# RWKV-7 scan: matrices in two layouts, products over four PE quarters, the inverse as compact 32x32 blocks

## The chip, the cores and the metric

The kernel runs on one core of a Trainium2 chip. The metric is the device time of one execution in microseconds.

## The reference, cut to what matters

The program is one layer of a hybrid encoder: SEQ 512, D_MODEL 1024, batch 1, float32. The changed part is the RWKV-7 scan, 16 heads of 64, once forward and once backward:

```python
def wkv7_scan(r, w, k, v, kk, a, reverse):
    ...
    def step(state, inp):
        r_t, w_t, k_t, v_t, kk_t, a_t = inp
        s_kk = jnp.einsum('bhvk,bhk->bhv', state, kk_t)
        new = (state * w_t[:, :, None, :]
               - s_kk[..., None] * (kk_t * a_t)[:, :, None, :]
               + v_t[..., None] * k_t[:, :, None, :])
        read = state if reverse else new
        return new, jnp.einsum('bhvk,bhk->bhv', read, r_t)
    _, ys = lax.scan(step, jnp.zeros((B, H, N, N), jnp.float32), xs, reverse=reverse)
```

The decay w and the rate a come from low-rank products through tanh and sigmoid; the sum of both directions is normalized by head, gets a bonus term and a gate. Around the scan stand adaLN modulation, one input projection, a Conformer convolution, a merge with an output projection, a mixture of 64 experts (top 8) and a last LayerNorm.

## The kernel before

The program is a row of stages, one function each: constants, modulation_and_norm (which also builds the scan's masks, scan_masks), projections_and_conv, rwkv (the scan), mix_and_route, moe, last_norm. Each stage has one instruction stream per engine, written out by hand, and semaphores between them.

The scan cuts the 512 steps into NCH = 8 chunks of C = 64. A job J is a pair of heads p and a direction d (p, d = divmod(J, 2)), 16 jobs. Channels lie on partitions: head 0 of the pair on 0 to 63, head 1 on 64 to 127. For each chunk and head a triangular 64x64 matrix is inverted by doubling: at each of LEVELS = 6 levels j the tile Tt is transposed (T, copied to Tn by ACT), multiplied by the rate matrix in RB (U, masked by DVE), and U by Tt (V, subtracted from Tt by DVE). At the last level only blocks of 32x32 are multiplied (by_block). The inverse is then applied (AC), and AC to the reading matrices (PR). base(J, n) adds up what does not depend on the state, and state (Z, n = 1 to 7) goes from chunk to chunk: PE multiplies by Sb, ACT scales the result to the next Sb (next_state).

by_head makes each product of two matmuls, one on the rows of each head, written to the same partitions. An f32 matmul appears in the trace as two passes (a weight load and a MATMUL each). All are recorded at the helper's line L1160.

PE's order is written by hand. Between the steps of job J the table FILL puts work of other jobs: Z of J-1, the transposes TV, TQ, TK, TB and the values MV of J, the grams GB and GK of J+1, the low-rank products ZW and ZA of J+2, the 128-wide sums SS, MEAN, VAR, BO and the gate G. The key ("A", "B" or "C" and the level) is the place: behind T, V or U. The engines ACT and DVE walk the same table. Results go through five PSUM banks in turn (BankUses): the semaphores full and free of a bank say that a product is there, and that it was read. Each 64x64 product of a job comes in two halves X of four chunks, one bank each. The states have two banks (sbank) and the output one (ybank).

ACT also computes, at the end of job J, the exponentials of the cumulated decays of job J+2 (exps: eE, eL for even jobs, GC, eN), which POOL multiplies into the keys QRI and KB (keys), and at step 1 of an even job the squares of the next pair. DVE runs the cumulative sum (scan, L1475), reciprocals in quarters (L1463, L1468) and the merge with the convolution branch. SP loads the inputs of a pair, its low-rank weights wst, and the gate's gst.

Of the kernel before, what the change touches and what calls it, by code (L numbers as in the profile page):

```python
# [92 lines left out]
MASKS = {"mlow": (LEVELS, C), "mup": (LEVELS, C), "mg": (2, 2, C), "eye": (C,), "sum64": (P,), "mean64": (P,), "cmask": (T,)}  # L93


def scan_masks(nc, g, ch, mlow, mup, mg):
# [37 lines left out]
    for name, wide in (("mlow", mlow[:]), ("mup", mup[:]), ("mg", mg[:].rearrange("p d n c -> p (d n) c"))):  # L134
        narrow = g[name][:] if name != "mg" else g[name][:].rearrange("p d n c -> p (d n) c")
        ch(nc.gpsimd.tensor_tensor(narrow, wide[:, :, 0:C], wide[:, :, C:P], ALU.add))
    ch(nc.gpsimd.tensor_tensor(g["eye"][:], g["ident"][:, 0:C], g["ident"][:, C:P], ALU.add))

# [727 lines left out]
def constants(nc, g):  # L866

    with ExitStack() as ctx:
# [5 lines left out]
        def _(pool):  # L874
# [18 lines left out]
NU = 4  # L893
BANKS = 5
# [6 lines left out]
FILL = {0: {"A0": (("Z", 1),), "C1": (("TV", 0), ("Z", 2)), "B1": (("Z", 3), ("TV", 1)), "A1": (("Z", 4), ("TQ", 0)),  # L901
# [7 lines left out]


def fills(J, at):

    p, d = divmod(J, 2)
    of = {"Z": J - 1, "GB": J + 1, "GK": J + 1, "ZW": J + 2, "ZA": J + 2, "BO": p, "G": p, "SS": p + 1, "MEAN": p - 1,
          "VAR": p - 1}
# [7 lines left out]
HALF_C = C // 2  # L923


def new_row(d):

    return HALF_C if d == 0 else 0


def new_col(d):

    return HALF_C - new_row(d)


# [4 lines left out]
class BankUses:  # L940
# [3 lines left out]
    def __init__(self):  # L944
        self.use, self.taken = {}, 0
        self.take([("GB", 0, 0), ("GB", 0, 1), ("GK", 0, 0), ("GK", 0, 1)])
        for J in range(JOBS):
            for j in range(LEVELS):
                if j > 0:
                    self.take([("U", J, X, j) for X in range(2)])  # L950
                    self.take(fills(J, f"C{j}"))
                    self.take([("V", J, X, j) for X in range(2)])
                    self.take(fills(J, f"B{j}"))
                if j < LEVELS - 1:
                    self.take([("T", J, X, j) for X in range(2)])
                    self.take(fills(J, f"A{j}"))
            self.take([("AC", J, k) for k in range(4)])
            self.take([("PR", J, k) for k in range(4)])
        self.take([("MEAN", PAIRS - 1, 0), ("VAR", PAIRS - 1, 0)])

    def take(self, keys):
        for key in keys:
            if key[0] != "Z":
                self.use[key] = (self.taken % BANKS, self.taken // BANKS)
                self.taken += 1


def rwkv(nc, g, w_up, a_up, g_up):
# [5 lines left out]
    uses = BankUses().use  # L974
    with ExitStack() as ctx:
# [16 lines left out]
        RBs = [s.sb(f"RB{d}", [P, NCH, 3, C]) for d in range(2)]  # L992
        MKs = [s.sb(f"MK{d}", [P, NCH, 2, C]) for d in range(2)]
        Tts = [s.sb(f"Tt{d}", [P, NCH, C]) for d in range(2)]
        Vtm = [s.sb(f"Vtm{i}", [P, NCH, C]) for i in range(2)]
        Kts = [s.sb(f"Kt{d}", [P, NCH, C]) for d in range(2)]
        Tn, U = (s.sb(n, [P, NCH, C]) for n in ("Tn", "U"))
        W, AC, RP = (s.sb(n, [P, NCH, 2, C]) for n in ("W", "AC", "RP"))
        Sb = s.sb("Sb", [P, 2, C])
        yt, yf, fsq, rstd, yn = (s.sb(n, [P, T]) for n in ("yt", "yf", "fsq", "rstd", "yn"))  # L1000
        fin = [s.sb(f"fin{i}", [P, 2, T]) for i in range(2)]
        mlow, mup, mg, eye, sum64, mean64, cmask = (g[n] for n in MASKS)
        bank = [s.ps(f"bank{i}") for i in range(BANKS)]
        sbank, ybank = [s.ps(f"sbank{i}") for i in range(2)], s.ps("ybank")
        full = [s.sem(f"full{i}") for i in range(BANKS)]
        free = [s.sem(f"free{i}") for i in range(BANKS)]
        names = """gst_ready kk_sq th logw scanned edone kk_done exps
            bd_ready start_ready s_full s_ready y_full y_read rkk bon_done gm_done cent squared kk_rn merged
# [13 lines left out]
        def half(X):  # L1022
            return slice(NU * X, NU * X + NU)

        def pair_of(J, k):

            c = order(J % 2)[2 * k:2 * k + 2]
            return slice(min(c), max(c) + 1)

        def wait_full(eng, key):  # L1030

            b, n = uses[key]
            eng.wait_ge(full[b], n + 1)
            return bank[b]

        def wait_read(eng, key):

            b, n = uses[key]
            eng.wait_ge(free[b], n + 1)
# [44 lines left out]
        def _(pool):  # L1084
# [27 lines left out]
            def keys(q):  # L1112

                p, d = divmod(q, 2)
                if q >= 2:
                    wait_read(pool, ("PR", q - 2, 3))
                pool.wait_ge(S["exps"], q + 1)
                ch.mark(nc.gpsimd.tensor_tensor(QRI[d][:, :, 0], v3(kk[p % 2][:]), v3(eE[:]), ALU.mult))
                ch.mark(nc.gpsimd.tensor_tensor(QRI[d][:, :, 1], v3(inb[p % 2][:, 0]), v3((eL if d == 0 else eE)[:]), ALU.mult))
                ch.mark(nc.gpsimd.tensor_tensor(KB[d][:, :, 1], v3(bb[:]), v3(eN[:]), ALU.mult))  # L1120
# [28 lines left out]
        def _(pe):  # L1149
            def begin(key):  # L1150
                b, n = uses[key]
                if n > 0:
                    pe.wait_ge(free[b], n)
                return bank[b]
# [7 lines left out]
            def by_head(out, lhsT, rhs, start=True, stop=True):  # L1162

                for hs in HEADS:
                    ins = mm(out[hs], lhsT[hs], rhs[hs], start, stop)
                return ins

            def by_block(o, u, lhsT, rhs, m, n):


                for h in range(2):
                    k = slice(HD * h + n, HD * h + n + HALF_C)
                    ins = mm(o[HD * h + m:HD * h + m + HALF_C, u * C + n:u * C + n + HALF_C], lhsT[k, m:m + HALF_C],
                             rhs[k, n:n + HALF_C])
                return ins

            def low_rank(q):


                p, d = divmod(q, 2)  # L1180
                pe.wait_ge(wst_ready[p % 2], 64 * (p // 2 + 1))
                o = [begin(("ZW", q, 0)), begin(("ZA", q, 0))]
                for h in range(2):
                    ts = slice(h * T // 2, (h + 1) * T // 2)
                    for w, name in enumerate(("ZW", "ZA")):
                        hs = HEADS[d if w == 0 else 1 - d]
                        ins = mm(o[w][:, ts], wst[p % 2][hs, w], lo[hs, w, ts])
                        if h == 1:
                            end(ins, (name, q, 0))

            def norm_kk(key):
                pe.wait_ge(S["kk_sq"], key[1] + 1)
                end(mm(begin(key)[:], sum64[:], sq2[:]), key)

            def mean(key):
                pe.wait_ge(S["y_read"], 2 * key[1] + 2)
                end(mm(begin(key)[:], mean64[:], yf[:]), key)

            def variance(key):
                pe.wait_ge(S["squared"], key[1] + 1)  # L1200
                end(mm(begin(key)[:], mean64[:], fsq[:]), key)

            def bonus(key):
                pe.wait_ge(S["rkk"], key[1] + 1)
                end(mm(begin(key)[:], sum64[:], sq[:]), key)

            def gate(key):
                pe.wait_ge(S["gst_ready"], 16 * (key[1] + 1))
                end(mm(begin(key)[:], gst[:], lo[:, 2]), key)

            def gram(key):
                name, q, X = key
# [3 lines left out]
                for u in range(NU):  # L1216
                    c = NU * X + u
                    ins = by_head(o[:, u * P:(u + 1) * P], KB[d][:, c, 1 if name == "GB" else 0], flat(QRI[d][:, c, 0:2]))
                end(ins, key)

            def turn(key):
                name, J, X = key
# [4 lines left out]
                for u in range(NU):  # L1227
                    c = NU * X + u
                    src = (inb[p % 2][:, 2, c * C:(c + 1) * C] if name == "TV" else QRI[d][:, c, 0] if name == "TQ" else
                           KB[d][:, c, 0 if name == "TK" else 1])  # L1230
                    ins = by_head(o[:, u * C:(u + 1) * C], src, eye)
                end(ins, key)

            def values(key):
                _, J, X = key
                wait_read(pe, ("TV", J - J % 2, X))
                wait_read(pe, ("GK", J, X))
                o = begin(key)
                for u in range(NU):
                    c = NU * X + u  # L1240
# [1198 lines left out]
```

## Time and profile before

| | us |
|---|---|
| median of 3 runs | 2048.57 |
| lowest and highest | 2018.04, 2057.55 |
| profiled execution | 2012.58 |
| its span, first to last instruction | 2010.8 |
| PE busy in the span | 1852.8 (92%) |
| DVE, ACT, POOL busy | 1362.6, 854.2, 510.5 |
| the scan, from its first products to its last | 471.8 to 1038.5 |

The busy time of PE is a sum over stages with different limits, so the scan has to be read by itself. PEclk is the granted TensorE clock as a share of full speed (2.4 GHz); its mean here is 0.972.

### The profile page before, as it was taken

Reading aid. Unit: us, or ns where it says so; the run is one execution under the profiler, and the core shown is the slowest. Engines: PE = TensorE matmul, PEld = TensorE weight load, DVE = VectorE, ACT = ScalarE, POOL = GpSimd, SP = SyncE. Lnnn points to the kernel's source line nnn. Section 1 sums busy time; section 2 is a strip of 40 time slices with the busy share of each in tenths; the row PEclk is TensorE's granted clock in tenths of the full one; section 3 lists DMA queues with packets and bytes.
Section 4 is the critical chain, followed back from the end, with each engine's and each line's share of the span. In section 5 each row is a group of like instructions: output and inputs, shape, how many; then the busy total and the mean of one; then the engine's idle time right before and its main releaser. Section 6 shows DMA issues by size and latency. Waiting matters only on the chain. (4 is left out here: it accounts for less than half of the span.)

```text
span 2010.8 us, 52645 instructions
## 1 busy us (share of the span) xinstructions
PE 1852.8 (92%) x20486; PEld 1402.0 (70%) x20486; DVE 1362.6 (68%) x2560; ACT 854.2 (42%) x1457; POOL 510.5 (25%) x462
## 2 busy tenths in 40 slices
PE   4999999999999999999969769999999989999976
PEld 2787766878988989898854446667766666777632
DVE  4699996554456565656546658888877777887707
ACT  1223224532454545455320025566655555665501
POOL 5000000230535344353302212323321212333213
PEclk9999999999999999999989879999999999999988
DMA  8636753431000110010015168999998888999944
GB/s 266 190 103 200 238 157 105 126 105 63 23 22 5 34 34 22 16 34 3 26 66 182 42 257 300 360 374 353 359 351 318 313 310 311 338 347 351 338 190 205
DMA packets 158617, 373.85 MB, mean 186 GB/s; under 512 B 21250, under 2 KB 95168, under 8 KB 131055
## 3 DMA queue, kind: packets, MB, share of 16 engines
q1 hardware_dynamic: 138208, 337.48, 46.8%
q0 software_dynamic: 19872, 33.60, 4.6%
q8 instruction: 141, 2.31, 0.5%
q10 hardware_dynamic: 367, 0.22, 0.1%
q14 instruction: 29, 0.24, 0.0%
HBM read 358.89 MB, written 51.13 MB: 204 GB/s over the span
## 5 line engine op out<-in xcount | busy, mean ns | idle before, releaser
L2199 DVE TENSOR_TENSOR moe_w_lo<-moe_raw,moe_w_hi 128x1024 fp32r<-128x1024 f32 x272 | 315.0, 1221 | 46.7 <-ACT moe_w_hi L2125 46.5
L2125 ACT ACTIVATE moe_w_hi<-moe_raw 128x1024 fp32r<-128x1024 f32 x272 | 265.3, 1047 | 134.0 <-DMA moe_raw<-in_exp_up 133.9
L2079 PE MATMUL moe_pY<-moe_wd,moe_hT 128*128 128x512 f32 x544 | 248.7, 601 | 0.5 <-ACT moe_hT L2140 0.5
L2069 PE MATMUL moe_pH<-moe_w_hi,moe_x_hi 128*128 128x512 f32 x544 | 220.1, 405 | 15.7 <-issue 8.8
L2003 POOL DMA_INDIRECT moe_xg<-scratch_u2d,moe_idx x70 | 94.1, 1344 | 527.4 <-issue 272.1
L573 PE MATMUL proj_bank<-u_hi,w_hi 128*128 128x512 f32 x536 | 213.7, 399 | 8.2 <-PEq L74 6.7
L2069 PE MATMUL moe_pH<-moe_w_lo,moe_x_hi 128*128 128x512 f32 x544 | 214.6, 394 | 0.0
L2069 PE MATMUL moe_pH<-moe_w_hi,moe_x_lo 128*128 128x512 f32 x544 | 214.4, 394 | 0.0
L573 PE MATMUL proj_bank<-u_hi,w_lo 128*128 128x512 f32 x536 | 210.0, 392 | 0.0
L573 PE MATMUL proj_bank<-u_lo,w_hi 128*128 128x512 f32 x536 | 209.8, 391 | 0.0
L2079 PEld LDWEIGHTS moe_pY<-moe_wd,moe_hT 128*128 128x128 f32 x544 | 100.0, 194 | 100.7 <-issue 99.9
L799 DVE SCALAR_TENSOR_TENSOR proj_hc<-proj_hp,cwT,proj_hc 128x512 f32<-128x512 f32 x240 | 162.3, 749 | 0.0
L573 PEld LDWEIGHTS proj_bank<-u_hi,w_hi 128*128 128x128 f32 x536 | 101.3, 189 | 43.6 <-issue 22.3
L2069 PEld LDWEIGHTS moe_pH<-moe_w_hi,moe_x_hi 128*128 128x128 f32 x544 | 103.9, 191 | 38.4 <-issue 16.5
L2069 PEld LDWEIGHTS moe_pH<-moe_w_hi,moe_x_lo 128*128 128x128 f32 x544 | 103.2, 190 | 22.1
L2069 PEld LDWEIGHTS moe_pH<-moe_w_lo,moe_x_hi 128*128 128x128 f32 x544 | 103.6, 190 | 20.1
L573 PEld LDWEIGHTS proj_bank<-u_lo,w_hi 128*128 128x128 f32 x536 | 101.3, 189 | 21.4
L573 PEld LDWEIGHTS proj_bank<-u_hi,w_lo 128*128 128x128 f32 x536 | 101.3, 189 | 21.4 <-issue 1.0
L2010 POOL DMA_INDIRECT scratch_ybuf<-moe_y,moe_sidx x68 | 96.2, 1415 | 41.9 <-issue 21.9
L2059 PE MATMUL moe_pX<-ident,moe_xg 128*128 128x128 f32 x544 | 80.0, 292 | 21.0 <-DMA moe_xg<-scratch_u2d,moe_idx 20.9
L1160 PE MATMUL rwkv_bank<-eye,rwkv_Tt 64*64 64x64 f32 x2560 | 90.2, 219 | 9.6 <-DVE rwkv_Tt L1570 8.7
L1160 PEld LDWEIGHTS rwkv_bank<-eye,rwkv_Tt 64*64 64x64 f32 x2560 | 82.1, 135 | 21.2 <-DVE rwkv_Tt L1570 14.5
(392 smaller groups left out, 3535.7 us busy)
## 6 DMA issues: line engine op xcount, KB each, us to landing
moe_raw<-in_exp_gate SPq DMA_DIRECT2D x69, 1024.0 KB, 7.0
moe_raw<-in_exp_up SPq DMA_DIRECT2D x69, 1024.0 KB, 9.6
moe_wd<-in_exp_down SPq DMA_DIRECT2D x68, 1024.0 KB, 7.1
w<-in_w_in SPq DMA_DIRECT2D x59, 512.0 KB, 4.1
pre<-in_ada_w SPq DMA_DIRECT2D x10, 2048.0 KB, 9.1
last_yb<-scratch_ybuf SPq DMA_DIRECT2D x4, 2560.0 KB, 25.5
scratch_rkv<-proj_st SPq DMA_DIRECT2D x24, 256.0 KB, 2.0
last_yb<-scratch_ybuf SPq DMA_DIRECT2D x4, 1536.0 KB, 19.9
```

What stands on the lines that cost most here:

```text
L573: ins = nc.tensor.matmul(bank[b][:], a[:, slot, k], x[:, k], start=(k == 0 and m == 0), stop=(k == KC - 1 and m == 2))
L799: ins = nc.vector.scalar_tensor_tensor(hc[:, k], src, cwT[:, k, j:j + 1], hc[:, k], ALU.mult, ALU.add)
L1160: return nc.tensor.matmul(out, lhsT, rhs, start=start, stop=stop)
L2003: pool.indirect_dma_start(out=xg[q][:], out_offset=None, in_=g["u2d"][:], in_offset=bass.IndirectOffsetOnAxis(ap=idx[q][:, 0:1], axis=0), ...
L2010: pool.indirect_dma_start(out=g["ybuf"][:], out_offset=bass.IndirectOffsetOnAxis(ap=sidx[q][:, 0:1], axis=0), in_=y[q][:], in_offset=None, ...
L2059: ins = nc.tensor.transpose(pX[h][:, k * P:(k + 1) * P], x3[:, 4 * h + k], g["ident"][:])
L2069: ins = nc.tensor.matmul(pH[:], a[:, k], w[p][:, k].rearrange("p w f -> p (w f)"), start=(k == 0 and n == 0), stop=(k == KC - 1 and n == 2))
L2079: ins = nc.tensor.matmul(pY[h][:], hT[:, f], wd[q][:, f, h * 512:(h + 1) * 512], start=(f == 0), stop=(f == 1))
L2125: nc.scalar.activation(w_hi[p][:, ks].rearrange("p k w f -> p w k f"), raw[p][:, :, ks], ACT.Copy) \
L2199: nc.vector.tensor_tensor(w_lo[p][:, ks].rearrange("p k w f -> p w k f"), raw[p][:, :, ks], w_hi[p][:, ks].rearrange("p k w f -> p w k f") ...
```

## The change

Only the scan and its masks change. Matrices are held in two layouts. One is that of before, the partition half for the head. In the other the partition half is the parity (or the half) of the chunk, and the head is in the free dimension. A product whose inputs lie in one layout writes the other, so its lines can go over both column halves of the array: crossed() lists chunk group i, head h and chunk parity c, with h choosing rows and c columns, or the other way round. TQ, the states and their sums keep the head's own quarter.

The inverse of a 64x64 matrix is kept as its two diagonal 32x32 blocks, Tt of 128x256 in all, beside its transpose Tn; both are updated by products in each of STEPS = 4 steps (U, then VT for Tn and V for Tt), so that only T0 transposes. GB is split into G0 (rate blocks, RAs), GS (first blocks of Tt) and G1. A fifth step makes the block off the diagonal; DVE and ACT put the whole inverse into Tf for apply_inverse. Three rotating units of two PSUM banks (UnitUses) take the place of five banks, and ACT and DVE read a product of all eight chunks in one instruction. sums(J, 0) and sums(J, 1) add up at the end of a job what base added between the states; there is one sbank. The output is read once per pair. exps(J+1) moves to the start of ACT's job J, keys(J+1) to the start of POOL's. Matmuls are recorded at L1158, and at L1162 where they add to a bank in use.

```diff
-FILL = {0: {"A0": (("Z", 1),), "C1": (("TV", 0), ("Z", 2)), "B1": (("Z", 3), ("TV", 1)), "A1": (("Z", 4), ("TQ", 0)),
-            "C2": (("Z", 5),), "B2": (("Z", 6), ("SS", 0)), "A2": (("Z", 7), ("TQ", 1)), "C3": (("MV", 0),),
-            "B3": (("GB", 0), ("TK", 0)), "A3": (("MV", 1), ("TK", 1)), "C4": (("GB", 1),), "B4": (("ZW", 0), ("ZA", 0)),
-            "A4": (("TB", 0),), "C5": (("GK", 0), ("TB", 1)), "B5": (("GK", 1), ("BO", 0), ("MEAN", 0))},
-        1: {"A0": (("Z", 1),), "C1": (("TQ", 0), ("Z", 2)), "B1": (("Z", 3), ("TQ", 1)), "A1": (("Z", 4), ("TK", 0)),
-            "C2": (("Z", 5), ("VAR", 0)), "B2": (("Z", 6),), "A2": (("Z", 7), ("TB", 0)), "C3": (("MV", 0),),
-            "B3": (("GB", 0), ("TK", 1)), "A3": (("MV", 1),), "C4": (("GB", 1),), "B4": (("ZW", 0), ("ZA", 0)),
-            "A4": (("TB", 1),), "C5": (("GK", 0),), "B5": (("GK", 1), ("G", 0))}}
+FILL = {0: {"A0": (("TV", 0),), "A1": (("Z", 1), ("ZW", 0)), "B1": (("Z", 2), ("SS", 0)), "A2": (("Z", 3), ("TQ", 0)),
+            "B2": (("Z", 4), ("MV", 0)), "A3": (("Z", 5), ("TK", 0)), "B3": (("Z", 6), ("TB", 0)), "A4": (("Z", 7),),
+            "B4": (("G0", 0), ("GS", 0)), "A5": (("G1", 0),), "B5": (("GK", 0),), "C": (("BO", 0), ("MEAN", 0))},
+        1: {"A0": (), "A1": (("Z", 1), ("ZW", 0)), "B1": (("Z", 2), ("VAR", 0)), "A2": (("Z", 3), ("TQ", 0)),
+            "B2": (("Z", 4), ("MV", 0)), "A3": (("Z", 5), ("TK", 0)), "B3": (("Z", 6), ("TB", 0)), "A4": (("Z", 7),),
+            "B4": (("G0", 0), ("GS", 0)), "A5": (("G1", 0),), "B5": (("GK", 0),), "C": (("G", 0),)}}
...
+            def crossed():
+
+                return [(i, h, c) for i in range(QUAD) for h in range(2) for c in range(2)]
...
+            def rate_blocks(key):
...
+                for i, h, c in crossed():
+                    hs, n = HEADS[h], 2 * i + c
+                    for kind in range(2):
+                        for b in range(2):
+                            at = (2 * i + kind) * HALF_C
+                            t = HALF_C * (b if kind == 0 else 1 - b)
+                            ins = mm(o[q32(c, b), h, at:at + HALF_C], KB[d][hs, n, 1, HALF_C * b:HALF_C * b + HALF_C],
+                                     QRI[d][hs, n, 0, t:t + HALF_C])
...
+            def turn_start(J):
+                key = ("T0", J, 0)
+                pe.wait_ge(S["start_ready"], J + 1)
+                o = begin(key)
+                for i, h, c in crossed():
+                    for b in range(2):
+                        ins = mm(o[q32(c, b), h, i * HALF_C:(i + 1) * HALF_C], Tts[J % 2][q32(h, b), QUAD * c + i], eye32[q32(h, b)])
+                end(ins, key)
...
+            def off_product(J, j):
+
+                key = ("U", J, j)
+                if j == 1:
+                    wait_read(pe, ("T0", J, 0))
+                    wait_read(pe, ("G0", J, 0))
+                else:
+                    wait_read(pe, ("VT", J, j - 1))
+                o = begin(key)
+                for i, h, c in crossed():
+                    for b in range(2):
+                        to = b if j <= STEPS else 1 - b
+                        ins = mm(o[q32(h, to), c, i * HALF_C:(i + 1) * HALF_C], RAs[J % 2][q32(c, b), h, i, 0 if j <= STEPS else 1],
+                                 Tn[q32(c, b), QUAD * h + i])
+                end(ins, key)
...
+            def step_inverse(J, j):
+
+                key = ("VT", J, j)
+                wait_read(pe, ("U", J, j))
+                if j > 1:
+                    wait_read(pe, ("V", J, j - 1))
+                o = begin(key)
+                for i, h, c in crossed():
+                    for b in range(2):
+                        ins = mm(o[q32(c, b), h, i * HALF_C:(i + 1) * HALF_C], Tts[J % 2][q32(h, b), QUAD * c + i],
+                                 U[q32(h, b), QUAD * c + i])
+                end(ins, key)
...
+            def step_turned(J, j):
+
+                key = ("V", J, j)
+                o = begin(key)
+                for i, h, c in crossed():
+                    at = (QUAD * c + i) * HALF_C
+                    for b in range(2):
+                        ins = mm(o[q32(h, b), 0, at:at + HALF_C], U[q32(h, b), QUAD * c + i], Tts[J % 2][q32(h, b), QUAD * c + i])
+                end(ins, key)
...
+            def apply_inverse(J):
+                key = ("AC", J, 0)
+                wait_read(pe, ("V", J, STEPS + 1))
+                pe.wait_ge(S["tf_ready"], J + 1)
+                wait_read(pe, ("TQ", J, 0))
+                wait_read(pe, ("MV", J, 0))
+                o = begin(key)
+                for h in range(2):
+                    for i in range(QUAD):
+                        for c in range(2):
+                            ins = mm(o[HEADS[c], h, i * P:(i + 1) * P], Tf[HEADS[h], QUAD * c + i], flat(W[HEADS[h], QUAD * c + i]))
+                end(ins, key)
...
+                turn_start(J)
+                fill(J, "A0")
+                for j in range(1, STEPS + 1):
+                    off_product(J, j)
+                    fill(J, f"A{j}")
+                    step_inverse(J, j)
+                    step_turned(J, j)
+                    fill(J, f"B{j}")
+                off_product(J, STEPS + 1)
+                fill(J, f"A{STEPS + 1}")
+                last_block(J)
+                fill(J, f"B{STEPS + 1}")
+                apply_inverse(J)
+                fill(J, "C")
...
-                             ("AC", J, k))
+                o = wait_full(act, ("T0", J, 0))
+                copied(("T0", J, 0), two(Tn[:]), o[:, :, 0:QUAD * HALF_C])
+                fill(J, "A0")
+                if d == 0 and p + 1 < PAIRS:
+                    squares(p + 1)
+                if J >= 1 and J + 1 < JOBS:
+                    exps(J + 1)
+                for j in range(1, STEPS + 1):
+                    fill(J, f"A{j}")
+                    fill(J, f"B{j}")
...
-                if J + 2 < JOBS:
-                    exps(J + 2)
...
+                if J >= 1 and J + 1 < JOBS:
+                    keys(J + 1)
                 if d == 0 and p >= 1:
                     gates(p - 1)
                 if d == 1:
                     bonus(p)
                 if J + 2 < JOBS:
                     decay_and_rate(J + 2)
-                    keys(J + 2)
             gates(PAIRS - 1)
```

PE's order, from the first transpose of the inverse in an odd job to behind the next product (eye: transposes; RP with Sb: a state step of the job ahead; xN counts products in a row). Before:

```order
L1160 MATMUL rwkv_bank<-eye,rwkv_Tt 64x64 x16
L1160 MATMUL rwkv_sbank<-rwkv_Sb,rwkv_RP 64x64 x2
L1160 MATMUL rwkv_ybank<-rwkv_RP,rwkv_Sb 64x64 x2
L1160 MATMUL rwkv_sbank<-rwkv_Vtm,rwkv_Kt 64x64 x2
L1160 MATMUL rwkv_sbank<-rwkv_AC,rwkv_RB 64x64 x2
L1160 MATMUL rwkv_ybank<-rwkv_MK,rwkv_Vtm 64x64 x2
L1160 MATMUL rwkv_ybank<-rwkv_RB,rwkv_AC 64x64 x2
L1160 MATMUL rwkv_bank<-rwkv_Tn,rwkv_RB 64x64 x16
L1160 MATMUL rwkv_bank<-eye,rwkv_inb 64x64 x8
```

All of it is 64 wide, and the state step brings four products of base with it.

PE's order at the start of a job after the change (wst with lo: low-rank products; sum with sq: a 128-wide sum):

```order
L1158 MATMUL rwkv_unit<-eye,rwkv_Tt 32x32 x32
L1158 MATMUL rwkv_unit<-eye,rwkv_inb 64x64 x16
L1158 MATMUL rwkv_unit<-rwkv_Tn,rwkv_RA 32x32 x32
L1162 MATMUL rwkv_sbank<-rwkv_Sb,rwkv_RP 64x64 x2
L1162 MATMUL rwkv_ybank<-rwkv_RP,rwkv_Sb 64x64 x2
L1158 MATMUL rwkv_unit<-lo,wst 128x256 x4
L1158 MATMUL rwkv_unit<-rwkv_U,rwkv_Tt 32x32 x32
L1158 MATMUL rwkv_unit<-rwkv_Tt,rwkv_U 32x32 x32
L1162 MATMUL rwkv_sbank<-rwkv_Sb,rwkv_RP 64x64 x2
L1162 MATMUL rwkv_ybank<-rwkv_RP,rwkv_Sb 64x64 x2
L1158 MATMUL rwkv_unit<-rwkv_sq,sum 128x512
```

The transposes in every level and the four products of base in every state step are gone from here; products in blocks alternate with 64-wide and 128-wide fill.

ACT's order from the end of one job into the next, before (AC: copies of the applied inverse):

```order
L1439 ACTIVATE rwkv_AC<-rwkv_bank 128x256 x4
L1377 ACTIVATE rwkv_eE<-rwkv_Es 128x512
L1380 ACTIVATE GC<-rwkv_Ls 128x8
L1381 ACTIVATE rwkv_eN<-rwkv_Ls 128x512
L1388 ACTIVATE rwkv_Sb<-rwkv_sbank,GC 128x64
L1352 ACTIVATE rwkv_Tn<-rwkv_bank 128x256 x2
L1388 ACTIVATE rwkv_Sb<-rwkv_sbank,GC 128x64
```

The exponentials of job J+2 stand at the end of ACT's job J, ahead of the first Sb of its chain of states.

ACT's order from the last instruction of one job into an even job, after the change:

```order
L1482 ACTIVATE rwkv_Sb<-rwkv_sbank,GC 128x64
L1447 ACTIVATE rwkv_Tn<-rwkv_unit 128x256
L1447 ACTIVATE rwkv_Vtm<-rwkv_unit 128x512
L1452 ACTIVATE rwkv_kk<-rwkv_inb,par 128x512
L1453 ACTIVATE rwkv_sq<-rwkv_inb,par 128x512
L1471 ACT_TABLE_LOAD
L1471 ACTIVATE rwkv_eE<-rwkv_Es 128x512
L1472 ACTIVATE rwkv_eN<-rwkv_Ls 128x512
L1475 ACTIVATE GC<-rwkv_Ls 128x8
L1482 ACTIVATE rwkv_Sb<-rwkv_sbank,GC 128x64
L1460 ACTIVATE rwkv_tw<-rwkv_unit,par 128x512
L1461 ACTIVATE rwkv_ta<-rwkv_unit,par 128x512
```

Now the exponentials and the squares stand between its first and its second, and ahead of the tanh.

## Rows read from the trace of the kernel before

**Rows 1.** Table of windows in the scan; busy us (instructions) of each engine, PEclk, DMA share, GB/s.

```profile
477.30:1027.50 550.20, 536.80 (x14765) 492.78 (x14766) 318.06 (x665) 268.85 (x629) 212.63 (x185) 1.00 0.08 22
1027.50:1038.50 11.00, 7.43 (x153) 5.43 (x148) 3.50 (x6) 3.20 (x8) 0.00 (x0) 0.99 0.01 1
```

**Rows 2.** Waits inside the scan (470 to 1035 us).

```profile
DVE rwkv_U L1550 <- PE rwkv_bank L1160: 142.0, 59, 3.8
...
PEld rwkv_bank L1160 <- DVE rwkv_Tt L1570: 14.5, 16, 1.7
...
PEld rwkv_bank L1160 <- DVE rwkv_MK L1482: 4.5, 6, 0.8
...
PE rwkv_sbank L1160 <- ACT rwkv_Sb L1388: 2.7, 6, 0.5
```

**Rows 3.** PE's timeline near the end of the scan; start us, us, then line, tiles, shape and passes.

```profile
1014.15 0.63 PE L1160 MATMUL rwkv_bank<-eye,pre 64*64 64x64 f32 x16
1014.62 1.11 PE L1160 MATMUL rwkv_bank<-eye,rwkv_Tt 64*64 64x64 f32 x32
...
1019.69 0.63 PE L1160 MATMUL rwkv_bank<-eye,pre 64*64 64x64 f32 x16
1020.25 0.69 PE L1160 MATMUL rwkv_bank<-rwkv_Tn,rwkv_RB 32*32 32x32 f32 x32
1021.09 0.69 PE L1160 MATMUL rwkv_bank<-rwkv_Tt,rwkv_U 32*32 32x32 f32 x32
1021.71 1.13 PE L1160 MATMUL rwkv_bank<-lo,rwkv_gst 128*128 128x512 f32 x2
1023.09 1.97 PE L1160 MATMUL rwkv_bank<-rwkv_W,rwkv_Tt 64*64 64x128 f32 x32 [0.26 <-DVE rwkv_Tt L1575]
1024.86 1.94 PE L1160 MATMUL rwkv_bank<-rwkv_RB,rwkv_AC 64*64 64x128 f32 x32
```

**Rows 4.** PE's timeline from 38.26 to 38.30 us, in modulation_and_norm.

```profile
38.27 0.64 PE L272 MATMUL mod_acc<-pre,cz 128*32 128x512 f32 x4
```

**Rows 5.** Groups of ACT's instructions in the scan.

```profile
L1352 ACT ACTIVATE rwkv_Tn<-rwkv_bank 128x256 f32<-128x256 f32 x160 | 59.0, 383 | 53.9 <-PE rwkv_bank L1160 45.9
...
L1366 ACT ACT_TABLE_LOAD x13 | 16.7, 1283 | 0.2
...
L1366 ACT ACTIVATE rwkv_tw<-rwkv_bank,par 128x512 f32<-128x512 f32 x14 | 9.6, 687 | 30.9 <-PE rwkv_bank L1160 30.9
...
L1377 ACT ACTIVATE rwkv_eE<-rwkv_Es 128x512 f32<-128x512 f32 x14 | 8.8, 630 | 13.8 <-POOL rwkv_Es L1105 13.8
...
L1418 ACT ACTIVATE rwkv_gbuf<-rwkv_bank 128x512 f32<-128x512 f32 x8 | 4.8, 598 | 30.4 <-PE rwkv_bank L1160 30.4
...
L1380 ACT ACTIVATE GC<-rwkv_Ls 128x8 f32<-128x8 f32 x14 | 2.8, 199 | 0.0
...
L1357 ACT ACTIVATE rwkv_kk<-rwkv_inb,par 128x512 f32<-128x512 f32 x4 | 2.9, 713 | 0.0
```

**Rows 6.** Groups of DVE's instructions in the scan.

```profile
L1570 DVE TENSOR_TENSOR rwkv_Tt<-rwkv_Tt,rwkv_bank 128x256 f32<-128x256 f32 x128 | 51.1, 416 | 43.9 <-PE rwkv_bank L1160 42.4
...
L1463 DVE RECIPROCAL rwkv_nrm<-rwkv_nrm 128x128 f32<-128x128 f32 x28 | 25.5, 933 | 0.0
...
L1482 DVE TENSOR_TENSOR rwkv_MK<-rwkv_bank,mg 128x512 f32<-128x512 f32 x32 | 22.0, 691 | 9.1 <-PE rwkv_bank L1160 8.6
```

**Rows 7.** Window and DMA view, 636 to 764 us; of the queue: packets, MB, share.

```profile
636.00:764.00 128.00, 125.52 (x3431) 115.01 (x3432) 75.15 (x156) 64.18 (x153) 59.63 (x52) 1.00 0.09 27
...
q8 instruction: 28, 0.46, 1.5%
...
wst<-in_a_up SPq DMA_DIRECT2D x2, 32.0 KB, 3.1
```

**Rows 8.** Windows around the start of the scan; columns as in rows 1.

```profile
468.00:471.80 3.80, 0.00 (x0) 0.00 (x0) 0.33 (x1) 0.00 (x0) 0.00 (x0) 1.00 0.18 69
471.80:475.20 3.40, 3.31 (x32) 3.31 (x34) 0.69 (x1) 0.00 (x0) 0.00 (x0) 0.50 0.68 225
```

More of the change, by code:

```diff
@@ L1020, in flat, with two @@
             return ap.rearrange("p a t -> p (a t)")
[L1022 to L1028, printed above, removed]
+        def two(ap):
+            return ap.rearrange("p (b i) t -> p b (i t)", b=2)
         def wait_full(eng, key):
-            b, n = uses[key]
-            eng.wait_ge(full[b], n + 1)
-            return bank[b]
+            u, n = uses[key]
+            eng.wait_ge(full[u], n + 1)
+            return unit[u]
         def wait_read(eng, key):
-            b, n = uses[key]
-            eng.wait_ge(free[b], n + 1)
+            u, n = uses[key]
+            eng.wait_ge(free[u], n + 1)
         def now_read(ins, key):
@@ L1150, in begin @@
             def begin(key):
-                b, n = uses[key]
+                u, n = uses[key]
                 if n > 0:
-                    pe.wait_ge(free[b], n)
-                return bank[b]
+                    pe.wait_ge(free[u], n)
+                return unit[u]
             def end(ins, key):
@@ new lines, in read_out, with sums @@
+            def read_out(J):
+                key = ("PR", J, 0)
+                o = begin(key)
+                for i, h, c in crossed():
+                    n = QUAD * h + i
+                    ins = mm(o[HEADS[h], c, i * P:(i + 1) * P], AC[HEADS[c], n, 0], flat(RBs[J % 2][HEADS[c], n]))
+                end(ins, key)
+            def sums(J, at):
+                d = J % 2
+                of_y = at
+                of_s = 1 - at
+                for i in range(QUAD):
+                    for h in range(2):
+                        n, c = QUAD * h + i, 2 * i + of_y
+                        cs, ks = slice(c * C, (c + 1) * C), HEADS[of_y]
+                        first = d == 0 and at == 0 and i == 0
+                        add(ybank[HEADS[h], cs], Vtm[ks, n], MKs[d][ks, n, 1], first)
+                        ins = add(ybank[HEADS[h], cs], AC[ks, n, 1], RBs[d][ks, n, 0], False)
+                    for h in range(2):
+                        n, c = QUAD * h + i, 2 * i + of_s
+                        if c == order(d)[NCH - 1]:
+                            continue
+                        cs, ks = slice(c * C, (c + 1) * C), HEADS[of_s]
+                        first = at == 0 and i == (0 if order(d)[NCH - 1] != of_s else 1)
+                        add(sbank[HEADS[h], cs], Kt[ks, n], Vtm[ks, n], first)
+                        ins = add(sbank[HEADS[h], cs], RBs[d][ks, n, 1], AC[ks, n, 1], False)
+                return ins
@@ new lines, in _ @@
+                fill(J, "C")
+                wait_read(pe, ("AC", J, 0))
+                wait_read(pe, ("TB", J, 0))
+                wait_read(pe, ("TK", J, 0))
+                wait_read(pe, ("G1", J, 0))
+                if J > 0:
+                    pe.wait_ge(S["y_full"], J)
+                if d == 0 and p > 0:
+                    pe.wait_ge(S["y_read"], p)
+                sums(J, 0).then_inc(S["ys_done"], 1)
+                read_out(J)
+                pe.wait_ge(S["ys_done"], J + 1)
@@ L1341, in _ @@
+                sums(J, 1).then_inc(S["s_full"], 1)
             for n in range(1, NCH):
-                state(("Z", JOBS - 1, n))
+                state(JOBS - 1, n)
             mean(("MEAN", PAIRS - 1, 0))
@@ L1417, in fill @@
                         o = wait_full(act, key)
-                        now_read(nc.scalar.activation((bon if name == "BO" else gbuf)[n % 2][:], o[:], ACT.Copy), key)
+                        copied(key, (bon if name == "BO" else gbuf)[n % 2][:], o[:, 0])
             for done in ("th", "exps"):
@@ new lines, in _ @@
+                Tt = Tts[d]
+                norms = d == 0 and p + 1 < PAIRS
+                devs = d == 1 and p >= 1
+                for j in range(1, STEPS + 1):
+                    o = wait_full(v, ("U", J, j))
+                    now_read(nc.vector.tensor_tensor(U[:].rearrange("p (b i) t -> p b i t", b=2),
+                                                     o[:, :, 0:QUAD * HALF_C].rearrange("p b (i t) -> p b i t", i=QUAD),
+                                                     rep(rep(mj[:, j], QUAD), 2), ALU.mult), ("U", J, j))
+                    fill(J, f"A{j}")
+                    if j >= 2 and norms:
+                        norm_inverse(j - 2)
+                    if j >= 2 and devs:
+                        inverse_deviation(p - 1, j - 2)
+                    o = wait_full(v, ("VT", J, j))
+                    now_read(nc.vector.tensor_tensor(two(Tn[:]), two(Tn[:]), o[:, :, 0:QUAD * HALF_C], ALU.subtract), ("VT", J, j))
+                    o = wait_full(v, ("V", J, j))
+                    now_read(nc.vector.tensor_tensor(Tt[:], Tt[:], o[:, 0, 0:NCH * HALF_C].rearrange("p (n t) -> p n t", n=NCH),
+                                                     ALU.subtract), ("V", J, j))
@@ L1586, in _ @@
[L1586 to L1601 removed]
+                wait_read(v, ("V", J, STEPS))
@@ new lines, in _ @@
+                own = slice(HALF_C * d, HALF_C * d + HALF_C)
+                nc.vector.tensor_scalar(Tf[:, :, own], Tt[:], side[:, d:d + 1], None, ALU.mult).then_inc(S["tf_ready"], 1)
+                if norms:
+                    norm_inverse(3)
+                if devs:
+                    inverse_deviation(p - 1, 3)
+                if d == 0 and p >= 1:
+                    output(p - 1)
+                fill(J, f"A{STEPS + 1}")
+                if J + 2 < JOBS:
+                    scan(J + 2)
@@ new lines, in _ @@
+                fill(J, f"B{STEPS + 1}")
+                fill(J, "C")
+                if devs:
+                    merge(p - 1, 0)
+                o = wait_full(v, ("PR", J, 0))
+                now_read(nc.vector.tensor_tensor(RP[:].rearrange("p (i b) a t -> p b i (a t)", b=2),
+                                                 QRI[d][:, :, 1:3].rearrange("p (i b) a t -> p b i (a t)", b=2),
+                                                 o[:].rearrange("p b (i t) -> p b i t", i=QUAD), ALU.subtract), ("PR", J, 0))
```

498 lines of the change are left out of this document (217 added, 281 removed).

## The prediction

> **What bounds the kernel now.** The first view is the table of windows over the scan [rows 1]. Its first products start at 471.8 us [rows 8], and its last end by 1038.5: 566.7 us of a span of 2010.8. In the first row PE is busy for 536.8 of 550.2 us, DVE for 318, ACT for 269 and POOL for 213, at the full granted clock and with 8% of the DMA time used. So the scan is PE's: 16 jobs of about 34.3 us. The second view is the list of waits [rows 2]. The long one is DVE's for PE (142 us in 59 waits); the other way round PE stands still for DVE's and ACT's tiles for 14.5 + 4.5 + 2.7 = 21.7 us, about 1.4 us a job. An edit counts here if it shortens what PE has queued, and it loses what it adds to those 1.4 us.
>
> The third view is PE's timeline [rows 3], which gives the price of a pass. An f32 product is recorded as two passes, so "x16" is eight products. Sixteen 64x64 passes take from 1014.15 to 1014.62, 29.4 ns each. A product of 64x128 costs twice that: 1.77 us from 1023.09 to 1024.86 for 32 passes, 55 ns each. From 1019.69 to 1020.25 are 0.56 us for another sixteen of 64x64; 0.47 are theirs, so 0.09 us go to the change to 32x32. The 32 passes from 1021.09 have 0.62 us to the next shape; less 0.095 that is 16.4 ns each. All of these use two tiles of the array at a time, one on each head's 64 rows.
>
> **The products, part by part.** The counts are of the two instruction orders. Before, the scan has 5856 products of 64x64, 1024 of 64x128 and 512 of 32x32: 5856 x 2 x 29.4 ns = 344 us, 1024 x 2 x 55 = 113, 512 x 2 x 16.4 = 17, together 474 us of the 567. The 56 low-rank and 39 full-width products stay.
>
> After, 2784 products of 64x64 are left. 672 (the state steps and TQ) stay on two quarters: 672 x 2 x 29.4 = 40 us. 2112 go over four quarters. If four run where two ran, a pass costs 14.7 ns: 62 us. Of 768 products of 64x128, 512 go over four quarters (512 x 2 x 27.5 = 28 us), and 256, those of apply_inverse, have h as the outer loop, so two quarters at a time share the same rows: between 14 and 28 us, I take 21. That column tiles on the same rows do run together is seen elsewhere in the program: four 128x32 products of 512 columns start inside a window of 0.04 us and their four end within 0.64 us [rows 4].
>
> The inverse becomes 9216 products 32 columns wide, 18432 passes, where 3328 products of 64x64 and the 512 of 32x32 stood for it and its transposes. This is the price that decides, and nothing before shows more than two 32x32 tiles at work. From below: the starts of [rows 4] come some 7 ns apart, 18432 x 7 ns = 129 us. From above: no better than with two tiles now, 16.4 ns, 302 us. I take 10 ns, 184 us, nearer to the lower row, because the 16.4 ns come with only two tiles in use, each then holding a pass for some 33 ns. The blocks of step_turned and start_blocks go over four tiles (33/4 = 8 ns), the others over eight (4 ns), so what is left is the start of an instruction pair. The sums are 40 + 62 + 28 + 21 + (129, 184, 302) = 280, 335 or 453 us against 474: **-194, -139 or -21 us**.
>
> On small products the Trainium skill ("TensorE: Matmul & The Clock Gate", Part 3: Packing small matmuls) draws each further tile as starting about 4 ns after the one ahead. By that the blocks would be 18432 x 4 = 74 us and the sum some 110 us lower than mine, an estimate from that page; the 16.4 ns of [rows 3] are four times as much with two tiles, and no row here has more of them, so the sum is made without it.
>
> **Changes of shape.** In the order, PE's product shape changes 150 times before and 390 times after, since every step now alternates 32-wide blocks with 64-wide fill. 240 more at 0.095 us are **+23 us**.
>
> **The waits.** The vector and scalar parts get fewer and wider instructions: a copy of 128x256 takes 383 ns and one of 128x512 598 [rows 5], so two become one and save a fifth; DVE's updates of 128x256 are 416 ns [rows 6] and stay one per update, the compact tile being 128x256 where there were two halves of that size. DVE falls from about 20 to some 17 us a job, ACT stays at about 16, both under the 29 us that PE keeps. In the steps DVE runs U, VT and V (3 x 0.42) and a reciprocal of 0.93 [rows 6], 2.2 us or with a merge 2.9, under PE's 3.1 to 3.8 us of blocks and fill: hidden; if blocks cost 7 ns, no longer quite.
>
> What is moved is exps(J+1): from behind the AC copies at the end of ACT's job J-1 to the start of job J, behind the copy of T0. On ACT, next_state(J-1,1) and the two tanh now queue behind it. In an even job that is the copy of T0 0.38, of Vtm 0.60, the squares 2 x 0.71, a table load 1.28, eE and eN some 0.63 each and GC 0.20, 5.1 us after T0 [rows 5]. PE has some 4.7 us of blocks, TV, Z1 and the low-rank products by then, and Z2 needs the Sb that ACT writes only at 6.2 us: 1.5 us. Then SS needs the unit of the low-rank products, which is free after two tanh of 0.69 at 7.6 us: 1.1 more. In an odd job there are no squares but eL in their place, and less PE work ahead: 1.1 us, and 0.7 between T0 and U1, where nothing fills (A0 is empty). That is 2.2 us a job on average, and about 1 more for the rest, where rows of before show 1.4 [rows 2]: 16 x (3.2 - 1.4), **+30 us**. It could be nothing, if PE reaches Z2 later than I count (blocks of 16.4 ns). It could be +58: at 7 ns, apply_inverse also waits for DVE's last stretch (V 0.42, G0, GS, G1 and the output at some 0.7 each, as reads of 128x512 take, a reciprocal 0.93 and the scaling, at most 0.4: 4.5 us [rows 6] against 3 of PE). POOL's keys(J+1) now open its loop and wait for the exps; bd_ready is needed only at G0, in step 4, some 15 us later: hidden. The masks' twenty small POOL instructions stand in an earlier stage where POOL is idle behind other engines: nothing.
>
> **The sum.** Taken: -139 + 23 + 30 = -86. At 7 ns with all waits -194 + 23 + 58 = -113, with no new waits some -130. At 16.4 ns -21 + 23 + 0 = +2. The profiled execution took 2012.6 us (span 2010.8), below the lowest of the three timed runs (2018.0, 2048.6, 2057.6); against it the forecast is 1927, against the median 1963. The spread lies between executions, and I take a time before halfway, 2031: **1945**. About 2% (41 us) is what a measurement of this kernel can tell from no change.
>
> **Rivals.** *Blocks no cheaper than now*: instruction pairs come every 16.4 ns however many tiles there are. For it: the only 32x32 rows are these. Against: [rows 4] has starts far closer. Price: +2 us, about 2033. *More gain*: PE comes to Z2 and SS no earlier than ACT, so the new waits stay away: -130, about 1901.
>
> *Slower: PE's instruction supply.* In 128 us of the scan the trace has 3431 products with 3432 weight loads and 28 packets of the instruction queue [rows 7], 245 instructions a packet, one each 4.6 us. After, 25.7 thousand passes make 51.5 thousand instructions, some 205 packets. It decides as soon as a packet takes longer than 567/205 = 2.76 us. The small loads of that stretch land in 3.1 us [rows 7]; if packets came one after the other at that pace, the scan would take 205 x 3.1 = 636 us, +69, about 2100. Against it: 28 packets took 0.46 MB and 1.5% of the DMA time, so several can be under way.
>
> *The change doesn't do what it says*: quarters on the same rows take turns. Then 64-wide products cost what they do now: +62 + 28 + 7 beside blocks at 16.4 ns, +99, about 2130. [Rows 4] speaks against it.
>
> *No price by width*: if a pass cost what a 64x64 pass costs now, 29.4 ns, however narrow it is, the blocks would be 18432 x 29.4 ns = 542 us, with 151 for the rest 693 against 474: +219 + 23, about 2270. The 16.4 ns of [rows 3] for half the width speak against it. The Trainium skill ("TensorEngine Tiling (Array Packing)", Performance Considerations, Instruction Overhead) states such a price, about 60 cycles for each matmul, and warns against dividing a dimension that is already small, which is what blocks 32 wide do; at 2.4 GHz that is 25 ns, and by it the sum would be some 160 us above that of before, an estimate from that page. The 16.4 ns lie under that too.
>
> The clock is no rival of its own: after 3.8 us without a product the granted clock was 0.50, the lower level, 1.2 GHz, for 3.4 us [rows 8]. My longest wait is 1.5 us, and where it doubles it is still shorter than that; if one such fall came in each job, 16 x 1.7 us = +27 us, inside the range.
>
> **Chances.** Forecast 0.60, more gain 0.10, blocks no cheaper 0.18, supply 0.07, taking turns 0.03, no price by width 0.02. The range goes from -130 on the mid frame less some spread, 1890, to blocks no cheaper on the median's frame, 2045; the three slower cases lie outside, with the tail of the forecast. Faster by over 2%: the forecast but for its end at 14 ns and above, and more gain, 0.68. Slower by over 2%: the three slower cases, 0.12. Within: 0.20.
>
> **What would show it.** The scan should end some 86 us earlier, 550 us of its middle becoming about 465. On PE's timeline 64-wide passes should come 15 ns apart and 32-wide ones 7 to 13 ns; 16 ns and more is the first rival. Among the waits, PE for Sb and ACT for PE should appear at the start of each job, behind a table load and eE. Packets of the instruction queue should come every 2.3 us with PE not waiting for them, and the granted clock stay at 1.00. The forecast is wrong if blocks cost over 14 ns, or if the waits are over 5 us a job.

## The result, and the profile after

The changed kernel takes 2288.0 us (2265.3 to 2304.3, ten runs) against 2049.8 before (2010.0 to 2077.3): a ratio of 1.129, interval 1.122 to 1.137. The times are medians of all executions, while this ratio and the ones below compare only the faster executions of either kernel. By the medians the change is 238 us slower, where 86 less were forecast. The profiled execution's span is 2296.5 us. Its scan lasts from 471.4 to 1285.1 us, 814 us where 566 stood, 248 more; the rest of the span's growth, 38 us, lies behind the scan, in code that is the same. That part took 973 us before and 1011 here, but 969 to 984 in three of the kernels below that share the changed scan, so it belongs to this execution and not to the change.

The table of windows over that stretch, columns as in [rows 1]:

```profile
473.40:1283.50 810.10, 595.34 (x25579) 496.51 (x25570) 264.12 (x425) 218.56 (x420) 213.16 (x185) 0.67 0.06 18
```

PE has 25.6 thousand passes instead of 14.8, but its busy time grew only from 537 to 595 us; 215 us are idle, and the granted clock is 0.67 instead of 1.00. DVE and ACT have less to do than before. The list of waits of the same stretch (in total, times, longest), to be read beside [rows 2]:

```profile
PEld rwkv_unit L1158 <- issue: 233.9, 207, 2.8
...
PEld rwkv_ybank L1162 <- ACT rwkv_AC L1447: 14.6, 14, 1.5
PEld rwkv_unit L1158 <- DVE rwkv_U L1661: 12.8, 22, 3.0
```

The waits for other engines are small. What stands out is the first row: 207 times PE's weight loads wait for nothing that the profile shows, 1.1 us each. The view of the DMA queues counts, over the scan, nearly as many packets of instructions:

```profile
q8 instruction: 203, 3.33, 1.7%
```

In PE's timeline (start, duration, passes, idle time before) many of these stops come after equal numbers of passes:

```profile
702.27 0.63 PE L1158 MATMUL rwkv_unit<-rwkv_Tt,rwkv_U 32*32 32x32 f32 x27
704.20 0.74 PE L1158 MATMUL rwkv_unit<-rwkv_Tt,rwkv_U 32*32 32x32 f32 x35 [1.30 <-issue]
704.87 1.37 PE L1158 MATMUL rwkv_unit<-pre 64*32 64x32 f32 x92
707.91 1.56 PE L1158 MATMUL rwkv_unit<-pre 64*32 64x32 f32 x100 [1.66 <-issue]
709.39 0.44 PE L1158 MATMUL rwkv_unit<-rwkv_Tn,rwkv_RA 32*32 32x32 f32 x27
712.05 0.66 PE L1158 MATMUL rwkv_unit<-rwkv_Tn,rwkv_RA 32*32 32x32 f32 x37 [2.22 <-issue]
```

Between two stops stand 35 + 92 = 127 and 100 + 27 = 127 passes, and a stop falls wherever the program is: in the middle of V, of the rate blocks, of a U. 128 passes are 256 instructions with their weight loads, which is about one packet: 245 by the count of [rows 7], 51452/203 = 253 over this scan. Worked out from the packet and matmul records of that stretch, in us:

```
packet starts   took   last pass starts   next pass starts
701.85          1.16   702.67             704.20
705.62          1.00   706.01             707.91
709.89          0.95   709.60             712.05
713.40          1.19   714.53             716.09
```

A packet sets out 1.4 to 2.0 us after PE has begun on the one ahead (1.2 in the median of the scan), takes 1 us, and PE goes on 1.2 to 1.5 us after it is there (median 1.4). From one packet's start to the next this round is 3.5 to 4.3 us long here. Over the scan it is 3.8 in the median, 4.0 in the mean and 3.2 at the shortest, and no packet sets out before the one ahead has landed. What makes up the round beside the transfer, no run here shows.

Before, PE took 565.5/120 = 4.7 us on average to use a packet up, so most of the round was hidden. The list of waits of before also has this row, the largest of PE's, which stands neither in [rows 2] nor in the prediction's sum of 21.7 us:

```profile
PEld rwkv_bank L1160 <- issue: 26.9, 63, 1.1
```

Such a row is not made of waits for packets alone. Worked out from the packet records, 9 of these 63 waits, 4.8 us together, end 1.0 to 1.7 us after a packet's arrival, as the stops above do. After the change it is 155 of 207, 206 of the 234 us.

### The profile page after: what moved, and what is told of

Read it like the earlier page. It is cut to its first block and busy times, and to the rows that moved or that the text cites. A ratio compares the mean times of both kernels' runs of the same rounds, so it can differ in the third digit from the quotient of the medians.

```text
span 2296.5 us, 73264 instructions
## 1 busy us (share of the span) xinstructions
PE 1910.5 (83%) x31238; PEld 1402.3 (61%) x31238; DVE 1303.8 (57%) x2312; ACT 805.1 (35%) x1241; POOL 493.5 (21%) x478
## 5 line engine op out<-in xcount | busy, mean ns | idle before, releaser
L2176 PE MATMUL moe_pY<-moe_wd,moe_hT 128*128 128x512 f32 x544 | 253.7, 610 | 0.5 <-ACT moe_hT L2237 0.5
L2100 POOL DMA_INDIRECT moe_xg<-scratch_u2d,moe_idx x70 | 84.8, 1211 | 587.2 <-issue 231.5
L1158 PE MATMUL rwkv_unit<-pre 64*32 64x32 f32 (+2 forms) x4096 | 102.8, 274 | 57.4 <-issue 53.0
L1158 PE MATMUL rwkv_unit<-rwkv_Tt,rwkv_U 32*32 32x32 f32 x4608 | 93.9, 224 | 40.7 <-issue 40.2
L588 PEld LDWEIGHTS proj_bank<-u_hi,w_hi 128*128 128x128 f32 x536 | 101.1, 189 | 43.0 <-issue 21.7
L1158 PEld LDWEIGHTS rwkv_unit<-pre 64*32 64x32 f32 (+1 forms) x4096 | 86.3, 164 | 66.0 <-issue 58.3
```

The source lines that it names most:

```text
L588: ins = nc.tensor.matmul(bank[b][:], a[:, slot, k], x[:, k], start=(k == 0 and m == 0), stop=(k == KC - 1 and m == 2))
L1158: return nc.tensor.matmul(out, lhsT, rhs, start=start, stop=stop)
L2100: pool.indirect_dma_start(out=xg[q][:], out_offset=None, in_=g["u2d"][:], in_offset=bass.IndirectOffsetOnAxis(ap=idx[q][:, 0:1], axis=0), ...
L2176: ins = nc.tensor.matmul(pY[h][:], hT[:, f], wd[q][:, f, h * 512:(h + 1) * 512], start=(f == 0), stop=(f == 1))
```

## The experiments

**Twice the instructions for the same columns** (halved):

```diff
-                        ins = mm(o[... i * HALF_C:(i + 1) * HALF_C], ..., U[q32(h, b), QUAD * c + i])
+                        for e in range(0, HALF_C, 16):
+                            ins = mm(o[... i * HALF_C + e:i * HALF_C + e + 16], ..., U[q32(h, b), QUAD * c + i, e:e + 16])
```

> The changed kernel with each 32-column product of U, VT and V issued as two of 16 columns: the same tiles, the same columns streamed in all, the same results, waits and work elsewhere, but 19519 products, 39.0 thousand passes instead of 25.7. Theory of instruction supply: 13.3 thousand passes are 104 packets more, at 3.8 to 3.95 us each 395 to 410 us more than the changed kernel, about 2690 us. Rival, the columns at the lower clock: unchanged, 2290 us. Rival, a price of 10 to 17 ns for each pass on the engine: 130 to 225 us more, 2420 to 2510.

Measured: 2665.4 us (two runs), 377 us more by the medians. The scan of the profiled execution lasts from 470.9 to 1686.2 us, 402 us more for 104 packets, 3.86 us each. Windows and packets of its scan:

```profile
473.00:1684.00 1211.00, 887.39 (x38883) 767.72 (x38877) 255.30 (x425) 219.31 (x420) 210.91 (x185) 0.56 0.05 13
```

```profile
q8 instruction: 307, 5.03, 1.8%
```

This is the instruction supply's number and neither of the rivals': the columns are the same, and each added pass would have to cost 30 ns, on an engine that within its bursts takes the 16-column ones of VT every 12 and those of V every 18 ns, at the lower clock.

**Fewer instructions for the same columns** (paired):

```diff
-                for i, h, c in crossed():
+                for i, h, c in pairs():
...
-                        ins = mm(o[q32(h, b), 0, at:at + HALF_C], U[...], Tts[J % 2][q32(h, b), QUAD * c + i])
+                        ins = mm(o[q32(h, b), 0, at:at + C], U[...], flat(Tts[J % 2][q32(h, b), QUAD * c + i:QUAD * c + i + 2]))
```

> The changed kernel with the 32-wide block products of start_blocks, U, VT, V and the last block taken two at a time: one product of 64 columns with the first one's stationary block, where two of 32 stood (the second block is then computed with the wrong stationary, so this leaves out half of the distinct products). The columns streamed, the tiles, the ACT, DVE and POOL work and all waits stay. Products in the scan fall from 12863 to 9023, passes from 25.7 to 18.0 thousand. Theory of instruction supply (PE stops after each packet of 256 instructions until the next one is there, about 3.8 us a packet): 60 packets fewer, 60 x 3.8 to 4.0 = 230 to 240 us less than the changed kernel, about 2050 us. Rival, the clock: the same columns at the same lower granted clock, so the same time, 2290 us. Rival, a price of the pass on the engine (10 to 17 ns as in the trace): 75 to 130 us less, 2160 to 2210.

Measured: 2083.4 us, ratio to before 1.030 (1.019 to 1.040): 205 us less than the changed kernel, where 230 to 240 were expected and the rivals had nothing or at most 130. Its scan, its packets and its first wait:

```profile
474.00:1104.00 630.00, 503.79 (x17929) 400.50 (x17921) 265.16 (x425) 217.02 (x420) 214.94 (x185) 0.78 0.07 21
```

```profile
q8 instruction: 143, 2.34, 1.5%
```

```profile
PEld rwkv_unit L1158 <- issue: 142.3, 199, 2.4
```

60 packets fewer, 180 us less in the scan. That is 3 us a packet, under the round of 3.8. Part of the rest is time that PE now waits for other engines: 19.1 us for DVE's U and 10.4 for ACT's Sb, where the changed kernel has 12.8 and 3.3. The granted clock is at 0.78 with no change aimed at it.

**The moved exponentials put back** (exps_back; the two calls stand again at the end of the loops of ACT and POOL):

```diff
-                if J >= 1 and J + 1 < JOBS:
-                    exps(J + 1)
...
+                if J + 2 < JOBS:
+                    exps(J + 2)
```

> The changed kernel with exps and keys back where they were: exps(J+2) at the end of ACT's job J, keys(J+2) at the end of POOL's. Theory of instruction supply: PE starves whatever ACT does, so within 1% of the changed kernel, 2265 to 2310 us. Rival, the moved exponentials (the waits that the prediction gave 30 us): 30 us less or more than that, 2260 us and below; if they were the main cause, back to about 2050.

Measured: 2293.7 us, ratio to before 1.136 (1.126 to 1.146), not distinguishable from the changed kernel's. PE's first wait is the same as well:

```profile
PEld rwkv_unit L1158 <- issue: 238.3, 207, 3.2
```

**The layouts without the small blocks** (wide; U and V in whole 64x64 matrices for five levels, VT for four):

```diff
-                    for b in range(2):
-                        ins = mm(o[q32(c, b), h, i * HALF_C:(i + 1) * HALF_C], Tts[J % 2][q32(h, b), QUAD * c + i], U[q32(h, b), QUAD * c + i])
+                    n = 2 * i + c
+                    ins = mm(o[HEADS[c], h, i * C:(i + 1) * C], Tts[J % 2][HEADS[h], n], U[HEADS[h], n])
```

> The changed kernel's two layouts, units, order of fills, sums and moved exponentials, but the inverse in whole 64x64 matrices instead of 32x32 blocks: U, VT and V for five levels as 64x64 products (U and VT over four quarters, V on two), T0 once, the grams with 128 columns. Products 7743, 15.5 thousand passes, about as many as before. Theory of instruction supply: 121 packets, 460 us at 3.8 us each against some 810 now, unless DVE's chain (128x512 tiles, three a level) ends later; 30 us a job gives 480: about 1960 us, below the kernel before. Rival, the clock (four quarters make PE wait, the clock falls, and at half of it a four-quarter pass costs what a two-quarter pass cost): about as before, 2030 to 2100. Rival, the moved work and the new waits: still well above before, 2200 and more.

Measured: 2038.5 us, ratio 0.994 (0.986 to 1.002). The 250 us are gone, so the moved work was not the cause; the 80 us that I expected below the kernel before were not there, though not for the clock: it is at 0.5 for only 73 us of the scan. Two rows of PE's waits are of like size:

```profile
PEld rwkv_unit L1142 <- DVE rwkv_U L1583: 64.9, 52, 3.5
PEld rwkv_unit L1142 <- issue: 64.8, 103, 1.8
```

Of the second, 44 waits with 34 us end as a packet's arrival would have them.

**Transposes of 128x128** (wide_turned; one instruction for two chunks and two heads):

```diff
-                        ins = mm(o[HEADS[c], h, i * C:(i + 1) * C], src, eye[hs])
+                        ins = nc.tensor.transpose(o[:, 0, i * P:(i + 1) * P], src, ident[:])
```

> As the kernel with whole 64x64 matrices, and the transposes TV, TK, TB and T0 each as four transposes of 128x128 (two chunks and two heads at once) where sixteen products of 64x64 stood; they land in the same layout. Products 7071, of them 224 transposes that should be one pass each: 13.9 thousand passes, 109 packets. Theory of instruction supply: 12 packets fewer than without, 45 us less if packets are what it waits for: 1910 to 1940 us. If PE waits for DVE or the clock has fallen instead, the same as without the transposes within 1%.

Measured: 2005.2 us, ratio 0.982 (0.973 to 0.991). The waits, and PE's timeline at the start of an even job:

```profile
PEld rwkv_unit L1142 <- DVE rwkv_U L1584: 62.7, 55, 3.5
...
PEld rwkv_unit L1142 <- issue: 44.9, 92, 1.6
...
DVE rwkv_nrm L1501 <- ACT rwkv_nrm L1430: 22.8, 7, 3.9
```

```profile
738.19 0.69 PE L1142 MATMUL rwkv_unit<-rwkv_U,rwkv_Tt 64*64 64x64 f32 x32
738.70 1.15 PE L1142 MATMUL rwkv_unit<-rwkv_Tt,rwkv_U 64*64 64x64 f32 x32
740.97 0.33 PE L1146 MATMUL rwkv_sbank<-rwkv_Sb,rwkv_RP 64*64 64x64 f32 x4 [1.12 <-ACT rwkv_Sb L1421]
...
742.22 1.10 PE L1142 MATMUL rwkv_unit<-rwkv_sq,sum 128*128 128x512 f32 x2 [0.80 <-ACT rwkv_ta L1400]
```

A transpose is one pass: the scan has 111 packets, 12 fewer, and is 23 us shorter. That is half of the 45 us expected, and the 1910 to 1940 rested on a kernel ahead of it at 1960. Of the 92 waits for issue only 20, 11 us, end as a packet's arrival would have them, so the expectation below is wrong to call all 45 us packets. The difference between wide and this kernel is 0.012 in the ratios, whose intervals overlap. With the supply less in the way the two waits that the prediction named at the start of a job show: 1.12 us for Sb, 0.80 for the second tanh.

**The waits taken out** (tuned; exps back, squares behind the fills of step 1, SS and norm_floor in step 3):

```diff
-                    if j == 1 and norms:
+                    if j == 3 and norms:
                         norm_floor(p + 1)
```

> The kernel with whole 64x64 matrices and 128x128 transposes (13.9 thousand passes), with what its trace shows PE waiting for put elsewhere: exps and keys back at the end of the job; the squares on ACT behind the fills of step 1, so that Sb and the tanh come first; the 128-wide sum SS in step 3 instead of 1, norm_floor behind step 3 and its reciprocals behind that, so that DVE's mask of U in step 2 no longer queues behind a wait for ACT's square root (3.9 us at most, 22.8 us in seven jobs). In that trace PE waits for DVE's U for 63 us and for packets 45 us. If the waits are what holds it: 20 to 40 us less, 1965 to 1985 us beside 2005. If the supply holds it at the same places anyway: the same within 1%.

Measured: 1965.9 us, ratio 0.972 (0.965 to 0.980). It is faster than the kernel before and the changed one, with as many passes as the one ahead of it. Among its waits DVE's U is shorter, the one for ACT's square root is gone, and Sb is down from 8.8 to 2.1 us:

```profile
PEld rwkv_unit L1142 <- DVE rwkv_U L1584: 54.9, 55, 2.0
```

By the ratios the waits were worth 0.010, 20 us; by the medians 39, but the kernel before stood 14 us lower beside this one. The intervals of the two ratios overlap, so the times alone do not show this gain apart from noise; the scan of the profiled execution is 27 us shorter, 511 us instead of 538.

## Why the prediction was wrong

**The step that failed** is the rival of the instruction supply: its price and the reason against it. A packet was priced at 3.1 us, the landing of a small load [rows 7], with a chance of 0.07, because packets took only 1.5% of the DMA time and "several can be under way". They are not: the round is 3.8 us, with 1 us of transfer in it, and the share of DMA time says nothing of a chain in which a packet sets out only when PE has begun on the one ahead. 203 packets at the 3.86 us that each further one cost in the halved kernel are 784 of the 814 us measured. The sum of the products had no such floor in it: 3.8 us over 128 passes are 30 ns a pass, and the passes of before already cost 29.4 [rows 3]. Here passes that got cheaper than that gained nothing, and each further one cost 30 ns.

The forecast that comes nearest to the measured 2288 us is the 2270 of *no price by width*, and that is luck: its 29.4 ns is a price of the pass on the engine, which the bursts below refute, and the 30 ns here are a packet's time shared out.

**The prices of the passes held.** The taken 10 ns for a block, at full clock (62 passes of VT over eight tiles, 9.4 ns each, then 62 of V over four until the next shape, 11.1 ns):

```profile
738.43 0.72 PE L1158 MATMUL rwkv_unit<-rwkv_U,rwkv_Tt 32*32 32x32 f32 x62
...
739.01 0.76 PE L1158 MATMUL rwkv_unit<-rwkv_Tt,rwkv_U 32*32 32x32 f32 x62
739.70 0.33 PE L1162 MATMUL rwkv_sbank<-rwkv_Sb,rwkv_RP 64*64 64x64 f32 x4
```

Four-quarter products of 64x64 come every 16 ns with their change of shape (32 from 738.19 to 738.70 in the timeline above), where 14.7 were taken. At the lower level, worked out from bursts of 25 passes and more, blocks still came every 10 ns in VT and every 14 in V, but 64x64 over four quarters every 27.6. So quarters on the same rows do work together, and the rivals of blocks no cheaper, of turns and of no price by width are refuted by their prices. The Trainium skill ("TensorEngine Tiling (Array Packing)", Instruction Overhead) states about 60 cycles for each matmul, an estimated 25 ns at 2.4 GHz; the 9.4 ns lie far below that. The 4 ns for a further tile that the Trainium skill draws ("TensorE: Matmul & The Clock Gate", Part 3) no run here shows as a mean over blocks.

**The waits**, 30 us, were of the right kind at the right places, but hidden behind the supply: exps_back changes nothing, and they show only in the kernels with fewer passes. In wide_turned PE waits 8.8 us for Sb and 10.3 for the second tanh in the whole scan, which is less than the 30. **The shapes' changes**, 23 us, can't be told apart in a PE that stands idle for 215 us.

**The clock** was wrongly set aside. "My longest wait is 1.5 us" left out the row for issue, with waits of 1.1 us in the mean and 2.8 at the longest, and PE runs at the lower level for 541 of 814 us. What it cost is a different matter: over the whole scan the mean distance of packets is 3.81 us in the 107 intervals wholly at the lower level and 3.77 in the 41 wholly at full speed. So the lower clock went mostly with the starving rather than caused it. How much it adds where a packet holds long products (the 54 mixed intervals have 4.43 us) was not tried apart and stays open.

**Two figures of the prediction** do not come out of its own terms. "No new waits" is priced at -130, but its terms give -139 + 23 = -116 at 10 ns a block and -194 + 23 = -171 at 7; and +2 on the median's frame is 2051, where 2045 closes the range. Neither moves the forecast near 2288.

## What to carry to other kernels

Count instructions before products are cut into smaller ones: here a starving PE got a packet of 256 instructions about every 3.8 us, 30 ns for each weight load and matmul, with 16 columns in them as with 32. Where passes already cost that much, a fuller array alone gained nothing (wide, 0.994); fewer and larger instructions (one 128x128 transpose for eight passes) go the right way. In a list of waits, many for "issue", as many as there are instruction packets and at equal counts of passes, are the sign; the share of DMA time is not. The row alone is not enough: set each wait beside the arrival of the packet ahead of it, because the kernel before had 63 such waits too, and few of them were for packets.

## What the runs showed of the hardware

Four 32-wide tiles on one diagonal take a pass every 11 ns or less at full clock, eight tiles every 9.4, where two took 16.4 [rows 3]. An f32 transpose of 128x128 is one pass where an f32 product is two: wide_turned has 7071 products, 224 of them transposes, and 13918 passes. The distance of instruction packets under starvation is nearly the same at both levels of PE's clock (3.81 and 3.77 us), and for products of 16 and of 32 columns (medians 3.76 and 3.78 us).
